# Earlier context loads, and a new division of the first head's setup in a diffusion layer

### Which function is being tuned?

```python
def decompress(ckv, w_ukv):
    kv = (ckv @ w_ukv).reshape(B, T, N_HEADS, QK_NOPE + V_HEAD)
    return kv[..., :QK_NOPE], kv[..., QK_NOPE:]

def block(args):
    qn_b, qp_b = args
    s = jnp.einsum('bqhd,bkhd->bhqk', qn_b, k_nope) + jnp.einsum('bqhr,bkr->bhqk', qp_b, k_pe)
    p = jax.nn.softmax(s.astype(jnp.float32) * scale, axis=-1).astype(v.dtype)
    return jnp.einsum('bhqk,bkhd->bqhd', p, v)

# context tokens attend to themselves; latent tokens attend to 512 cached + 2048 latent keys
# fourier_mix: real part of a 2-D FFT over tokens and 64 channels, then a 64x64 product per group
# then: output projection, gated residual, 16 experts (each takes its top 2n/16 tokens), final norm
```

### What was edited?

The weights and queries of the context attention are loaded by the Fourier stage, after its own tables, into tiles allocated around both stages. In the latent attention, the constant rows leave VectorE: ScalarE writes the rotary rows of the first `khi`, GpSimd those of the second, both ones rows and both rotary rests. The 5 value units of the first head are no longer done before the 24 chunks of maxima, but after chunks 1, 3, 5, 7 and 9. TensorE waits for the constant rows in several steps: the first rotary rows before the chunks, all the rest after the row of negative maxima.

```diff
--- before.py
+++ after.py
@@ -155,8 +155,13 @@
             mixing_in(nc, a, pers)
             clear_semaphores(nc, pers["sems"])
             pers["fmixT"] = sbm("fmixT", [P, FW // P, NTOK])
-            fourier(nc, a, pers)
-            context_attention(nc, a, pers)
+            with ExitStack() as early:
+                pers["c_w_ukv"] = early.enter_context(nc.sbuf_tensor("c_w_ukv", [P, H, NOPE + VH], F32))
+                pers["c_qT"] = early.enter_context(nc.sbuf_tensor("c_qT", [QK + 1, H, CTX], F32))
+                pers["c_loaded"] = early.enter_context(nc.semaphore("c_loaded"))
+                pers["sems"].append(pers["c_loaded"])
+                fourier(nc, a, pers)
+                context_attention(nc, a, pers)
             attention(nc, a, pers)
             clear_semaphores(nc, pers["sems"])
             mixing_out(nc, a, pers)
@@ -714,6 +719,10 @@
                 for q, f in enumerate(("cos", "sin")):
                     sp.dma_start(tab[name][q][:], a[f"k_{f}_{name}"].rearrange("(k p) f -> p k f", p=P)).then_inc(s, 16)
 
+            sp.dma_start(t["c_w_ukv"][:], a["w_ukv"][0].rearrange("c (h d) -> c h d", h=H)).then_inc(t["c_loaded"], 16)
+            for i in range(CT):
+                sp.dma_start(t["c_qT"][0:QK, :, i * P:(i + 1) * P], a["s_q"][i]).then_inc(t["c_loaded"], 16)
+
         @block.gpsimd
         def _(pool):
             nc.gpsimd.memset(wblk[:], 0.0).then_inc(zeroed, 1)
@@ -835,25 +844,18 @@
         sb = lambda name, shape, dt=F32: x.enter_context(nc.sbuf_tensor(name, shape, dt))
         sem = lambda name: t["sems"].append(x.enter_context(nc.semaphore(name))) or t["sems"][-1]
         HP, K0 = H // 2, PAST + LAT
-        wt = sb("c_w_ukv", [P, H, NOPE + VH])
-        kc, qc = sb("c_kT", [QK + 1, H, CTX]), sb("c_qT", [QK + 1, H, CTX])
+        wt, qc, loaded = t["c_w_ukv"], t["c_qT"], t["c_loaded"]
+        kc = sb("c_kT", [QK + 1, H, CTX])
         Vc = sb("c_values", [P, CT, H, VH + 1])
         nm, prob = sb("c_neg_max", [P, H, CT]), sb("c_probT", [P, H, CT, CTX])
         OTs, rinv = sb("c_outT", [VH + 1, H, CTX]), sb("c_row_inv", [P, 2, CT])
         bank = [x.enter_context(nc.psum_tensor(f"c_ps{b}", [P, 512], F32)) for b in range(8)]
-        loaded, ropes, filled = sem("c_loaded"), sem("c_rope_rows"), sem("c_constants")
+        ropes, filled = sem("c_rope_rows"), sem("c_constants")
         k_done, k_copied, v_done, v_copied = sem("c_k_done"), sem("c_k_copied"), sem("c_v_done"), sem("c_v_copied")
         a_done, max_done, row_done, row_copied = sem("c_a"), sem("c_max"), sem("c_row"), sem("c_row_copied")
         s_done, exp_done, pv_done, o_copied = sem("c_s"), sem("c_exp"), sem("c_pv"), sem("c_o_copied")
         ot_done, inv_done, o_done = sem("c_ot"), sem("c_inv"), sem("c_o")
         block = x.enter_context(nc.Block())
-
-        @block.sync
-        def _(sp):
-            sp.dma_start(wt[:], a["w_ukv"][0].rearrange("c (h d) -> c h d", h=H)).then_inc(loaded, 16)
-            for i in range(CT):
-                src = a["s_q"][i].rearrange("p h q -> p h q")
-                sp.dma_start(qc[0:QK, :, i * P:(i + 1) * P], src).then_inc(loaded, 16)
 
         @block.tensor
         def _(pe):
@@ -1007,6 +1009,7 @@
         kv_ps = x.enter_context(nc.psum_tensor("kv_ps", [P, CH], F32))
         OT_ps = x.enter_context(nc.psum_tensor("OT_ps", [P, CH], F32))
         w_loaded, q_loaded, constants = sem("a_w_loaded"), sem("a_q_loaded"), sem("a_constants")
+        k_ropes, k_ones, k_rests = sem("a_k_ropes"), sem("a_k_ones"), sem("a_k_rests")
         unit_done, unit_hi, unit_split = sem("a_unit_done"), sem("a_unit_hi"), sem("a_unit_split")
         a_done, max_done, nm_done = sem("a_chunk"), sem("a_chunk_max"), sem("a_neg_max")
         row_done, row_copied = sem("a_row_done"), sem("a_row_copied")
@@ -1022,8 +1025,10 @@
         totals, halved = sem("a_totals"), sem("a_halves")
         assert H * GH == 6 * DK - M0 and MOD_STEP < T_STEP
         first_ps = [kv_ps, O_ps, sum_ps, OT_ps]
+        FIRST_V = {2 * i + 1: NC + i for i in range(UNITS - NC)}
         PRIMED = RING
         A0 = NS + AHEAD
+        rope = t["kpeT"][NOPE:QK, 0:KL]
         block = x.enter_context(nc.Block())
 
         def done(j, s, per):
@@ -1164,7 +1169,8 @@
             load_w(0)
             for g in two:
                 load_q(0, g, 0)
-            sync.wait_ge(constants, 8)
+            sync.wait_ge(k_ropes, 2)
+            sync.wait_ge(k_rests, 2)
             load_mod(0, 0)
 
             def pair(j, last=False):
@@ -1191,12 +1197,18 @@
                 pe.sem_inc(ring, PRIMED)
             for once in (row_done, ot_done):
                 pe.sem_inc(once, 1)
-            for u in range(UNITS):
+            for u in range(NC):
                 pe_unit(pe, u, 0, first_ps[u % 4], min(u, 3))
-            pe.wait_ge(constants, 8)
+            pe.wait_ge(k_ropes, 1)
             for s in range(A0):
                 pe_chunk(pe, 0, s)
+                if s in FIRST_V:
+                    pe_unit(pe, FIRST_V[s], 0, first_ps[FIRST_V[s] % 4], 3)
+            pe.wait_ge(constants, 2)
             pe_row(pe, 0, 0, UNITS)
+            pe.wait_ge(k_ropes, 2)
+            pe.wait_ge(k_ones, 2)
+            pe.wait_ge(k_rests, 2)
 
             def body(j):
                 def scores(s):
@@ -1277,6 +1289,7 @@
                 act.sem_inc(ring, PRIMED)
             for once in (row_copied, o_copied, sums_copied):
                 act.sem_inc(once, 1)
+            nc.scalar.copy(khi[0][NOPE:QK, :], rope).then_inc(k_ropes, 1)
             act_q(act, 0, 0)
             for u in range(UNITS):
                 act_unit(act, u, 0, 0, first_ps[u % 4])
@@ -1324,21 +1337,14 @@
                 dve.sem_inc(ring, PRIMED)
             for once in (unit_split, o_done):
                 dve.sem_inc(once, 1)
-            rope = t["kpeT"][NOPE:QK, 0:KL]
             nc.vector.memset(ones[:], 1.0).then_inc(constants, 1)
             nc.vector.tensor_copy(ident_r[:], t["ident"][:]).then_inc(constants, 1)
-            dve.wait_ge(constants, 1)
-            for s in two:
-                split_hi(nc.vector, khi[s][NOPE:QK, :], rope).then_inc(constants, 1)
-                nc.vector.tensor_copy(khi[s][QK:QK + 1, :], ones[QK:QK + 1, 0:1].broadcast_to([1, KL]))\
-                    .then_inc(constants, 1)
-            for u in range(UNITS):
+            for u in range(NC):
                 dve_unit(dve, u, 0, 0, first_ps[u % 4])
-            dve.wait_ge(constants, 6)
-            for s in two:
-                split_lo(nc.vector, klo[s][NOPE:QK, :], rope, khi[s][NOPE:QK, :]).then_inc(constants, 1)
             for s in range(A0):
                 dve_chunk(dve, 0, s)
+                if s in FIRST_V:
+                    dve_unit(dve, FIRST_V[s], 0, 0, first_ps[FIRST_V[s] % 4])
 
             def out_scaled(j, g):
                 dve.wait_ge(ot_done, group_done(j, g))
@@ -1392,8 +1398,21 @@
         def _(pool):
             pool.sem_inc(p_lo_done, PRIMED)
             pool = PlainWaits(pool, passed)
-            for g in two:
-                pool_q(pool, 0, g)
+            pool_q(pool, 0, 0)
+            pool.wait_ge(q_split, 1)
+            nc.gpsimd.tensor_copy(khi[1][NOPE:QK, :], rope).then_inc(k_ropes, 1)
+            pool.wait_ge(constants, 1)
+            pool.wait_ge(k_ropes, 2)
+            nc.gpsimd.tensor_copy(khi[0][QK:QK + 1, :], ones[QK:QK + 1, 0:1].broadcast_to([1, KL])).then_inc(k_ones, 1)
+            pool.wait_ge(k_ones, 1)
+            pool_q(pool, 0, 1)
+            pool.wait_ge(q_split, 2)
+            split_lo(nc.gpsimd, klo[0][NOPE:QK, :], rope, khi[0][NOPE:QK, :]).then_inc(k_rests, 1)
+            pool.wait_ge(k_rests, 1)
+            split_lo(nc.gpsimd, klo[1][NOPE:QK, :], rope, khi[1][NOPE:QK, :]).then_inc(k_rests, 1)
+            pool.wait_ge(k_rests, 2)
+            nc.gpsimd.tensor_copy(khi[1][QK:QK + 1, :], ones[QK:QK + 1, 0:1].broadcast_to([1, KL])).then_inc(k_ones, 1)
+            pool.wait_ge(k_ones, 2)
             def body(j):
                 for s in range(S):
                     pool.wait_ge(pv_done, done(j, s - RING, S))
```

### Where does the old version spend its time?

One profiled execution on the slowest core, in us unless ns is written; L12 is line 12 of the kernel. 1 busy time (PEld: TensorE's weight loads), 2 busy tenths in 40 slices (PEclk: granted clock), 3 DMA queues, 4 the chain that ended last, 5 costly groups with the idle time before them and its releaser, 6 DMA issues. The chain is left out here.

```text
span 2924.8 us, 45767 instructions
## 1 busy us (share of the span) xinstructions
PE 2616.3 (89%) x13577; PEld 2108.9 (72%) x13577; DVE 1862.4 (64%) x3378; ACT 1462.2 (50%) x2628; POOL 1252.1 (43%) x1155
## 2 busy tenths in 40 slices
PE   6999698899999999999999799931699999999990
PEld 3899556477877787878787588830588888888880
DVE  2444413788888888888888433358665656566553
ACT  1444202378777787877777522220154444444432
POOL 0333300377777787877778433230012121221214
PEclk8999899799999999999999899965599999999995
DMA  6222300000000000001000223330366867767637
GB/s 209 64 69 70 123 1 18 27 21 22 26 24 22 21 25 22 22 21 29 21 21 18 88 108 109 115 104 0 98 198 152 212 167 191 188 173 205 159 99 280
DMA packets 251668, 259.02 MB, mean 89 GB/s; under 512 B 20800, under 2 KB 213552, under 8 KB 251248
## 3 DMA queue, kind: packets, MB, share of 16 engines
q1 hardware_dynamic: 230400, 207.20, 23.2%
q0 software_dynamic: 10752, 38.05, 6.2%
q10 hardware_dynamic: 10352, 11.81, 1.1%
HBM read 201.13 MB, written 56.07 MB: 88 GB/s over the span
## 5 line engine op out<-in xcount | busy, mean ns | idle before, releaser
L129 POOL TENSOR_TENSOR probT_lo<-probT,probT_hi 128x512 fp32r<-128x512 f32 x640 | 819.9, 1291 | 253.6 <-ACT probT_hi L1307 209.3
L1111 DVE TENSOR_REDUCE chunk_max<-A_ps 128x1 f32<-128x512 f32 x640 | 436.8, 684 | 150.4 <-PE A_ps L1103 137.5
L1304 ACT ACTIVATE probT<-S_ps 128x512 f32<-128x512 f32 x640 | 382.6, 598 | 196.5 <-PE S_ps L1213 163.3
L1366 DVE TENSOR_TENSOR sum_ps<-sum_ps,probT 128x512 f32<-128x512 f32 x608 | 417.6, 687 | 11.2 <-ACT probT L1304 10.0
L1307 ACT CAST probT_hi<-probT 128x512 fp32r<-128x512 f32 x640 | 397.4, 621 | 22.0 <-PE O_ps L1253 1.7
L2036 POOL DMA_INDIRECT s_acc<-ys,idx x48 | 86.0, 1791 | 517.4 <-DVE ys L2150 517.4
L1103 PE MATMUL A_ps<-k_hi,q_hi 96*128 96x512 f32 x640 | 264.0, 416 | 12.6 <-DVE k_lo L129 7.6
L1251 PE MATMUL O_ps<-probT_hi,v_hi_lo 128*128 128x512 f32 x640 | 265.9, 416 | 0.0
L1211 PE MATMUL S_ps<-q_hi,k_hi 97*128 97x512 f32 x640 | 260.6, 407 | 4.2 <-issue 2.3
L1253 PE MATMUL O_ps<-probT_lo,v_hi_lo 128*128 128x512 f32 x640 | 255.5, 399 | 1.5 <-POOL probT_lo L129 1.5
L1212 PE MATMUL S_ps<-q_lo,k_hi 96*128 96x512 f32 x640 | 256.1, 400 | 0.0
(11 more groups left out here) (343 smaller groups left out, 6027.1 us busy)
## 6 DMA issues: line engine op xcount, KB each, us to landing
w_piece<-in_w_e_gate SPq DMA_DIRECT2D x64, 512.0 KB, 6.1
w_piece<-in_w_e_up SPq DMA_DIRECT2D x64, 512.0 KB, 6.6
w_piece<-in_w_e_down SPq DMA_DIRECT2D x64, 512.0 KB, 6.4
kpeT<-in_w_mod SPq DMA_DIRECT2D x32, 512.0 KB, 3.7
s_rows<-row SPq DMA_DIRECT2D x18, 520.0 KB, 2.9
s_acc<-kpeT SPq DMA_DIRECT2D x18, 512.0 KB, 2.6
z<-s_acc SPq DMA_DIRECT2D x18, 512.0 KB, 7.1
wm<-in_w_mod SPq DMA_DIRECT2D x8, 1024.0 KB, 11.8
```

Source lines behind the costliest of these rows:

```text
L129: return eng.tensor_tensor(lo, src, hi.bitcast(F32), ALU.subtract)
L1111: nc.vector.reduce_max(mx[:, i, c:c + 1], A_ps[s % 2][:], AX.X).then_inc(max_done, 1)
L1304: nc.scalar.activation(prob[s % RING][:], S_ps[s % 2][:], ACT.Exp, scale=SCALE).then_inc(exp_done, 1)
L1366: ins = nc.vector.tensor_tensor(sum_ps[:], sum_ps[:], prob[s % RING][:], ALU.add)
```

### What were the times without the change?

| | |
|---|---|
| time, median of 3 (lowest to highest) | 2924.41 us (2923.05 to 2927.9) |
| the profiled execution's own time | 2926.63 us |
| its span | 2924.8 us |
| granted TensorE clock, mean of the span | 0.932 |
| TensorE busy | 2616.3 us (89%) |
| VectorE busy | 1862.4 us (64%) |
| ScalarE busy | 1462.2 us (50%) |
| GpSimd busy | 1252.1 us (43%) |

### What happened to the run time?

The edit saved 0.5% of the run time.

| kernel | median, us | lowest to highest | runs | ratio to before (95% interval) |
|---|---|---|---|---|
| before | 2924.41 | 2923.05 to 2927.9 | 5 | |
| changed | 2909.00 | 2908.7 to 2911.77 | 5 | 0.995 (0.9939 to 0.9961) |

The change takes 15.4 us off, half a per cent. The profiled execution has a span of 2907.1 us against 2924.8 us. TensorE stays at 2613.4 us of busy time, and the mean granted clock stays at 0.932.

A forecast was written before the change was run, and what follows sets the result against it. Single waits in a dependent chain were taken to set the time: 7.6 us (query wait) + 1 us (key matmuls) + 3.5 us (setup, limited by GpSimd) = 12 us, from 2924.4 to 2912.5 us, range 2906 to 2919.

The forecast's parts named there:

- The wait for the context queries: Between Fourier stage and first context matmul: early loads let key matmuls begin about 0.4 us after its end, 7.6 us gone.
- The clock in the key matmuls: Context stage: the 5.89 us of key matmuls may shrink by up to 2.4 us if shorter idle keeps the clock up; 1 us counted.
- GpSimd, not VectorE, ends the wait of the first scores: Latent attention's setup: GpSimd, starting after the last unit near 535.5 us, finishes about 552 us; VectorE's maxima end near 547 us.
- The gain in the setup: Latent attention before the first score matmul: only 3.5 us of a possible 8.5 us come, because scores wait for GpSimd.
- VectorE's own chain: Latent attention's setup: maxima with five value splits between them end near 547 us, a possible 8.5 us gain.
- The steady state untouched: Attention's steady state: the change leaves it untouched.
- The way to slower: Setup: GpSimd 2.8 times slower beside VectorE, its last 17 us becoming 47 us, about 2939 us; held unlikely, slower 0.03.

### Why was the prediction right, and where one term of it was too small?

The main cause of the measured 15.4 us is that two waits left a chain of dependent work that nothing else overlaps. The context queries were no longer waited for at the barrier: with the early loads alone the kernel took 2916.0 us against 2924.9 us, 8.9 us less. And the constant key rows no longer stood in VectorE's program before the maxima of the first head: with the loads and the moved rows, but without the interleaving of value units, it took 2906.0 us, 10.0 us less again. The setup, from the first load of the latent attention to its first score matmul, fell there from 41.8 to 32.4 us in the profiles. The whole change, with the interleaving, took 2909.0 us. The prediction was 2912.5 us, between 2906 and 2919 us; it forecast a gain of 12 us, and 15.4 us came.

**The wait for the context queries, 7.6 us: right.** The gap between the last Fourier operation and the first context matmul fell from 8.10 to 0.32 us, which is 7.78 us. With the loads alone moved the gap was 0.33 us, so this part needs nothing of the rest of the change.

**The clock in the key matmuls, counted as 1 us of at most 2.4 us: both ends were seen.** The 16 matmuls took 5.89 us before. They took 5.33 us in two profiled executions of the changed kernel and 3.64 us in the five other kernels with early loads, all behind the same 2 us of idle time; the granted clock was 0.68 in the one stretch and 1.00 in the other. So this term is 0.6 to 2.3 us. The Fourier and context stages are the same in all these kernels, which differ only in the latent attention that comes later; still it was the larger gain in each of the five and the smaller in both executions of the changed kernel. No run explains that.

**GpSimd, not VectorE, ends the wait of the first scores: right.** The first score matmul was released by GpSimd's last ones row, 4.6 us after the row of maxima was ready. When GpSimd wrote its rows before the second query split, this wait vanished and the kernel took 2904.7 us; of this 4.3 us gain the profiles show 2.4 us in the setup, and another 1.7 us in the key matmuls of the context stage, which that edit does not touch. The reason given, that GpSimd can begin only behind the last value unit, is shown by two executions of the changed kernel whose last units came at different times: both had the first score 16.13 us after ScalarE began that unit's high part.

**The gain in the setup, 3.5 us: the direction right, the size wrong.** This is the step that missed. The setup was to fall from 41.7 to about 38.2 us and fell to 34.1 us, 7.6 us less, in the first profiled execution of the changed kernel. The mis-sized term is the start of GpSimd's chain. The prediction put ScalarE's cast of the second query group 21.7 us after the first load (535.5 less 513.81 us), and it came after 18.3 us (521.39 less 503.14 us), 3.4 us sooner. Most of that is the pace of the ten maxima and five value units before it. By the prediction's figures they take 10.5 us (ten maxima at 20.0/24 us, from rows in which the clock was at 0.50, and five splits at 0.43 us on VectorE). At full clock they took 8.4 us (513.44 to 521.87 us, from the first of these maxima to the start of the eleventh), which is VectorE's own work: 1.27 us for two maxima and 0.42 us for a split, five times. The fifth key unit also left TensorE 0.5 us sooner than assumed (9.0 for 9.6 us after the first load): before the change its weights had waited 1.20 us for VectorE's split of the first unit, which then stood behind the constant rows, and now they did not wait; the unit before it also took 1.09 us for 1.34 us. The rest of the miss is in GpSimd's own work: the cast, the query rest, two rests of 5.6 us and a ones row of 2.3 us took 15.9 us to the first score, against 16.5 us.

In a second execution of the same kernel the clock fell amid the units, the ten maxima and five units took 10.7 us (515.52 to 526.23 us), and the setup came out at 36.7 us, 5.0 us less than before. That this is near the 10.5 us is luck: of the five groups two ran at full clock, one across the fall and two at the lower clock. Where the clock was at the lower level throughout, in the kernel with the rows back on VectorE, a group of two maxima and a value unit took 2.56 us, so that five would take 12.8 us (an estimate), and TensorE sets the pace with 1.80 us for the unit. The price counted the splits on VectorE and nothing for the units on TensorE; it was 2.1 us too much for the one level and 2.3 us too little for the other.

**VectorE's own chain, 8.5 us of possible gain: too small.** The row of maxima was ready 29.5 us after the first load, so that 12 us would have been open in that execution. But that was not reached: with GpSimd out of the way TensorE was at the lower clock from the third value unit on, the maxima came later, and the setup was 31.8 us, 10 us less than before. Whether GpSimd's new order had a part in the earlier fall of the clock is not shown.

**The steady state untouched: right.** From the first score to the end it was 2369.3 us before and 2369.9 us after.

**The way to slower, GpSimd 2.8 times slower beside VectorE: did not happen, and its mechanism was another.** The two rests took 5.6 us each beside maxima that VectorE reads from PSUM, with the query rest at 1.27 us. The 3.84 us of before was a wait inside one instruction, not a slower pace; the last section shows it. Its sum was off as well: scores 27 us later and 8.6 us gained before them give about 2943 us, not 2939 us.

What part the interleaving has: none that could be told from the noise, and in the changed kernel rather a harmful one. By itself it took the setup from 41.8 to 40.0 us. Beside the moved rows it delays the unit behind which GpSimd may start, from 13.1 to 18.3 us after the first load: the setup was 32.4 us without it and 34.1 and 36.7 us with it. The medians (2906.0 against 2909.0 and 2909.6 us) point the same way, but the intervals of the ratios overlap, and 1.7 us of the difference may be the key matmuls. With GpSimd's rows ahead of the query split the setup was 31.8 us with the interleaving and 32.3 us without it.

### What carries over to other kernels?

Where stages end in barriers and the next one begins with a load, move the load, not the work: here 7.8 of 8.1 us came back. When work moves from a full engine to idle ones, look at where in the idle engine's program it stands. It inherits every wait ahead of it, and a change that was meant to help elsewhere (here units beside maxima) can push that wait later. Price a dependent chain at both levels of TensorE's clock when short gaps stand in it (here 0.2 to 2 us), since two executions of one program can fall on different sides, and count at each level what every engine of the chain has to do: the limit went from VectorE at the full clock to TensorE at the lower one.

### What did the runs show of the hardware?

**VectorE and GpSimd take turns.** Before the change GpSimd's query rest started at 529.01 us, 0.1 us after the first of two rests on VectorE. It lasted 3.84 us, but 1.27 us alone. The two VectorE rests are here by themselves, first from the kernel before and then from a kernel in which VectorE wrote them while GpSimd did nothing (shortest, median and longest in ns, start of the first and of the last in us):

```profile
L129 DVE TENSOR_TENSOR k_lo<-kpeT,k_hi x2: 2818/3346/3874, 528.9 to 531.7; 32x2560 fp32r<-32x2560 f32 x2
```

```profile
L129 DVE TENSOR_TENSOR k_lo<-kpeT,k_hi x2: 2810/2814/2817, 514.1 to 516.8; 32x2560 fp32r<-32x2560 f32 x2
```

The first rest took its usual 2.8 us beside GpSimd and ended near 531.7 us; GpSimd ended 1.1 us later, at 532.85 us, about its own 1.27 us; and the second rest was longer by 1.06 us, just that time. So each waited for the whole of the other's instruction, and neither ran at a shared pace. The case the other way round stands in the kernel before as well. There GpSimd came first:

```profile
514.52 1.49 DVE L124 CAST k_hi<-kpeT 32x2560 fp32r<-32x2560 f32 x1
...
517.43 1.26 POOL L129 TENSOR_TENSOR q_lo<-q_group,q_hi 96x512 fp32r<-96x512 f32 x1 [161.07 <-ACT q_hi L1134]
...
517.56 2.48 DVE L124 CAST k_hi<-kpeT 32x2560 fp32r<-32x2560 f32 x1
```

GpSimd was not slowed, and VectorE's cast, 1.49 us alone, took 2.48 us and ended 1.35 us after GpSimd; in two further kernels, with 2.55 and 2.56 us, it ended 1.35 us after it again. The Trainium skill, "SBUF — State Buffer", section "SBUF: two separate sides", states this as a rule: the port pair that the two engines share is an exclusive lock, held for a whole instruction by whoever starts first, and a VectorE operation with two SBUF inputs takes it against a GpSimd operation that reads SBUF. This case's trace agrees, with the 3.84, 2.82 and 3.87 us above. The maxima, which VectorE reads from PSUM, did not hinder GpSimd: 5.60 to 5.61 us a rest beside them in all five profiled executions in which GpSimd wrote the rests.

**GpSimd's price of a column.** 2560 columns took 5.6 us with two inputs and 2.31 us with one, 2.4 times as much. The Trainium skill, "GPSIMD Engine Reference", section "Elementwise — side-by-side cycle accounting", gives about 2.6 cycles for an element of an operation with two inputs and 1.03 for a loop body that only its read and write ports bound; with the 1.2 GHz of the same page an estimate is 5.5 and 2.2 us. The trace agrees to about 0.1 us.

**The clock fell at different places of the same program.** In one execution of the changed kernel TensorE reached the full clock some 7.6 us after the first load and kept it until 20.4 us after it (523.5 us). In another it reached it after about 7 us and lost it 14.0 us after the load (518.9 us), with the same instructions in the same order. With GpSimd's rests written before the second query split the third value unit was already at the lower level, 12.8 us after the first load. Before each fall TensorE had been working in a chain with VectorE's maxima: it was busy for 10.1 of 11.4 us, for 4.1 of 4.7 us and for 3.7 of 4.3 us, and none of its pauses was longer than 0.5 us. A unit's 8 matmuls of 64 columns cost 1.00 us at one level and 1.80 us at the other, a pair of maxima with a unit about 1.7 and 2.56 us.
